# A hybrid decoder block on 8 cores: the first eight FFN input tiles transposed by DMA, the loads of w_down and of x's last eight tiles issued in the FFN

## The chip, the cores and the metric

One Trainium2 chip, all 8 cores. Each core computes one batch element of 2048 tokens on its own; the cores do not talk to each other. The metric is the device time in microseconds of the slowest core.

## The reference

One decoder block in float32. 16 meta tokens are put in front of x. Then, with `D_MODEL` 1024, sequence 2048, `D_FF` 2816:

```
xn  = rms_norm(h, pre_mix_norm)
mix = mixer(xn)                     # combined input projection, a 3-tap gated convolution group,
                                    # a 31-tap convolution with layer norm and silu, output projection w_out
h   = h + rms_norm(mix, post_mix_norm)
ff  = (silu(xn2 @ w_gate) * (xn2 @ w_up)) @ w_down      with xn2 = rms_norm(h, pre_ffn_norm)
h   = h + rms_norm(ff, post_ffn_norm)                   # the meta tokens are dropped
```

## The kernel before, in words

There is no scheduler: the order of every engine's instructions is written out by hand, and every dependence is a semaphore. TensorE (PE) is meant to run without a gap. The kernel has these stages: normalising and transposing x, the input projection with the convolutions, the output projection, the FFN in two halves (`hf` 0 and 1) of 1024 tokens, each with 22 steps f of gate and up matmuls and then 8 tiles of down matmuls.

The change is about the **output projection and the first FFN half**.

*Output projection.* 16 tiles i of 128 tokens (the loop with the `proj`-like matmuls at L659, 16 matmuls a tile into a pair of PSUM banks `bank_o(i)`). Each tile then goes through ScalarE and VectorE: `post_stats(i)` (ScalarE: two squares with sums at L873, a square root at L876), `post_norm(i)` (VectorE: sum L1145, reciprocal L1148, two scaled writes into `h` at L1151, which count up `s_post`). Only then is the bank pair free for a later tile. POOL waits for `s_post`, and adds x to `h[:, i, :]` by an accumulating DMA (L362, semaphore `d_h[i]`). At i = 4 to 11 the loop also forms the FFN input of tile i - 4: `xn2_norm(i - 4)` waits for `d_h[i - 4]` on ScalarE, takes the squares (L710) and a root (L712), and VectorE writes the bf16 tile `xn` (L915, L917; `s_fn`). In the old kernel PE transposes this tile through the identity at i = 6 to 13 (L462, 8 small matmuls, banks 6 and 7) and VectorE copies the result to `xn2T` (L1162). So banks 6 and 7 serve the transposes, and from tile 4 on the projection has three bank pairs.

*Queues.* POOL issues, in program order, the accumulating loads of x and 8 of the 22 loads of `w_down` (L370) as tiles finish, and after the last tile the FFN weight chunks (`load_chunk`, L259; a ring `wring` of 6 chunks, so three steps f) with one more `w_down` load after each up chunk (L375). Chunk n waits until chunk n - 6 has been used. SP issues the `y` tiles that layer norm produced (`unphase`, L422, semaphores `d_y`), then waits for all posts, reloads `gain_b` (L428), and later issues the DMA transposes of tiles 8 to 15 (L432), which is how the second FFN half already gets its input.

*Start of the FFN.* Step f has four groups of 8 matmuls (gate and up for each 512 tokens), q = 2f + t2. Group q = 0 needs the first tiles of `xn2T` and the post of tile 13; q = 2 needs the post of tile 15.

Of the kernel before, what the change touches and what calls it, by code (L numbers as in the profile page):

```python
# [7 lines left out]
BF16 = mybir.dt.bfloat16  # L8
# [6 lines left out]
NT = S // 128  # L15
# [9 lines left out]
NWR = 6  # L25
# [16 lines left out]
def build_nc():  # L42
# [145 lines left out]
    s_bvm, s_bgm = sem("s_bvm"), sem("s_bgm")  # L188
    s_l1, s_l2 = sem("s_l1"), sem("s_l2")
    s_bc, s_bh, s_bb = sem("s_bc"), sem("s_bh"), sem("s_bb")  # L190
    s_mix, s_tr2 = sem("s_mix"), sem("s_tr2")
    s_ba, s_bu, s_down = sem("s_ba"), sem("s_bu"), sem("s_down")

    s_gain, s_xsq, s_xln, s_xrs = sem("s_gain"), sem("s_xsq"), sem("s_xln"), sem("s_xrs")
# [9 lines left out]
    s_tap1, s_tap0 = sem("s_tap1"), sem("s_tap0")  # L204
    s_lsub, s_lmul = sem("s_lsub"), sem("s_lmul")
    s_psum, s_prs, s_post, s_res = sem("s_psum"), sem("s_prs"), sem("s_post"), sem("s_res")
    s_frs, s_fn, s_x2T, s_act = sem("s_frs"), sem("s_fn"), sem("s_x2T"), sem("s_act")

# [24 lines left out]


    def bank_o(i):
        return (2, 4, 0, 6)[i] if i < 4 else 2 * (i % 3)

    def adds(m):  # L240
        return 3 * (m // 4) + m % 4
# [4 lines left out]
    def ln_pieces(m):  # L246

        return range(max(0, (m - 4) * 16 // 12), max(0, (m - 3) * 16 // 12))

    def chunk_landed(eng, n):  # L250
        eng.wait_ge(d_w[n % NWR], 16 * (n // NWR + 1))
# [2 lines left out]
    def pool_prog(pool):  # L254
# [83 lines left out]
        for n in range(C_F + NWR):  # L338
# [12 lines left out]
            if n in (6, 8, 10, 11):  # L351
# [3 lines left out]
                pool.wait_ge(s_bg, NU)  # L355
                pool.dma_start(out=w_out[:, hh * 2:(hh + 1) * 2, :].rearrange("p k e -> p (k e)"),
                               in_=w_out_d[:, hh * 2 * D:(hh + 1) * 2 * D]).then_inc(d_wo, 16)
        f = 0
        for i in range(NT):

            pool.wait_ge(s_post, 2 * i + 2)
            pool.dma_start(out=h[:, i, :], in_=x_rows(x_v, i), accum_op=ALU.add).then_inc(d_h[i], 16)  # L362
            if i == 0:

                pool.wait_ge(s_yb, 32)
                pool.wait_ge(s_ya, 16)
                for j in range(NYB):
                    pool.wait_ge(d_y[j], 128)
            while f < (i + 1) // 2:
                pool.dma_start(out=w_down[:, f:f + 1, :], in_=w_down_v[:, f:f + 1, :]).then_inc(d_wd, 16)  # L370
                f += 1
        for n in range(C_F + NWR, len(chunks)):
            load_chunk(n)
            if n % 2 == 1 and f < NF:
                pool.dma_start(out=w_down[:, f:f + 1, :], in_=w_down_v[:, f:f + 1, :]).then_inc(d_wd, 16)  # L375
                f += 1


    def sp_prog(sp):
        def load_x(i):  # L380
            if i >= NXS:
                sp.wait_ge(s_xn, i - NXS + 2)
            sp.dma_start(out=ystage[:, i % NXS, :], in_=x_rows(x_v, i)).then_inc(d_x[i % NXS], 16)

        sp.dma_start(out=grow, in_=gains_d[0:1, :]).then_inc(d_ga, 16)
        sp.dma_start(out=meta_sb, in_=meta_d.rearrange("(t r) d -> r t d", r=NPH)).then_inc(d_meta, 16)
        for i in range(4):
            load_x(i)
        sp.dma_start(out=cw, in_=cw_d).then_inc(d_cw, 16)
        sp.dma_start(out=parT[:, :], in_=par_d).then_inc(d_par, 16)  # L390
# [36 lines left out]
        sp.wait_ge(s_post, 2 * NT)
        sp.dma_start(out=gain_b[:, :], in_=gains_d[3:4, :].partition_broadcast(128)).then_inc(d_gb, 16)  # L428

        def xn2_tr(i):  # L430
            sp.wait_ge(s_fn, i + 1)
            sp.dma_start_transpose(out=xn2T[:, :, (i - 8) * 128:(i - 7) * 128], in_=xn[i % 2][:, :]).then_inc(  # L432
                d_tr[i % 2], 16)

        sp.wait_ge(s_bu, 2 * NF)
        xn2_tr(8)
        xn2_tr(9)
        for i in range(NT):
            if 10 + i < NT:
                xn2_tr(10 + i)  # L440
            if i < NT - 1:
                sp.wait_ge(s_res, 2 * i + 2)
                sp.dma_start(out=x_rows(out_v, i), in_=h[:, i, :]).then_inc(d_out, 16)
            else:
                for dh in range(2):
                    sp.wait_ge(s_res, 2 * i + dh + 1)
                    sp.dma_start(out=x_rows(out_v, i)[:, dh * 512:(dh + 1) * 512],
                                 in_=h[:, i, dh * 512:(dh + 1) * 512]).then_inc(d_out, 16)
        sp.wait_ge(d_out, 16 * (NT + 1))


    def pe_prog(pe):
# [174 lines left out]
                    ln_sums(m - 1)  # L627


        def xn2_tr(i):  # L630
            pe.wait_ge(s_fn, i + 1)
            if i >= 2:
                pe.wait_ge(s_x2T, i - 1)
            else:
                pe.wait_ge(s_post, 8)
            transpose_tile(banks[6 + i % 2], xn[i % 2], 128, s_tr2)

        pe.wait_ge(d_wo, 64)
        for i in range(NT):
            if i % 4 == 0:  # L640
                pe.wait_ge(s_ya, 12 + i // 4 + 1)
                for lc in range(4):
                    pe.wait_ge(d_y[(i + lc) % NYB], 32 * (i // 4 + 1))
            if i >= 7:
                pe.wait_ge(s_post, 2 * (i - 3) + 2)
            elif i >= 4:
                pe.wait_ge(s_post, 2 * (i - 4) + 2)
            elif i == 0:
                pe.wait_ge(s_ca, 20)
            elif i == 1:  # L650
                pe.wait_ge(s_ya, 16)
            elif i == 2:
                pe.wait_ge(s_cact, 20)
            else:
                pe.wait_ge(s_msq, NG)
                pe.wait_ge(s_var, NG)
            for dh in range(2):
                for k in range(KD):
                    mm = pe.matmul(banks[bank_o(i) + dh][:, :], y[:, k, i * 128:(i + 1) * 128],  # L659
                                   w_out[:, k, dh * 512:(dh + 1) * 512], start=(k == 0), stop=(k == KD - 1))  # L660
                mm.then_inc(s_mix, 1)
            if 6 <= i <= 13:
                xn2_tr(i - 6)

        for hf in range(2):
            for f in range(NF):
# [3 lines left out]
                for t2 in range(2):  # L672
                    n = 2 * (hf * NF + f) + t2
                    q = 2 * f + t2
                    if hf == 0 and q < 4:
                        pe.wait_ge(s_x2T, 8)
                        pe.wait_ge(s_post, 2 * NT if q >= 2 else 2 * (NT - 2))
                    elif hf == 1 and q < 4:
                        pe.wait_ge(d_tr[0], 32 * t2 + 32)
                        pe.wait_ge(d_tr[1], 32 * t2 + 32)  # L680
                        pe.wait_ge(s_post, 2 * (NT + 8) if q >= 2 else 2 * (NT + 6))
# [26 lines left out]
    def act_prog(act):  # L708
# [170 lines left out]
        def xn2_norm(i):  # L879
            act.wait_ge(d_h[i], 16)  # L880
            if i >= 10:
                act.wait_ge(d_tr[i % 2], 16 * (i // 2 - 4))
            elif i >= 2:
                act.wait_ge(s_tr2, i - 1)
            norm_stats(i, h[:, i, :], xn[i % 2][:, :], 128, F_SS + i, F_STD + i, s_fsq, s_fstd)


        act.wait_ge(s_bb, 16)
        act.wait_ge(s_ya, 16)
        act.wait_ge(s_lmul, 16)  # L890
        act.wait_ge(s_yb, 32)
        for i in range(NT):
            post_stats(i, bank_o(i), h[:, i, :], M_SH, M_ST, M_STD)
            if 4 <= i < 12:
# [17 lines left out]
    def dve_prog(dve):  # L912
# [240 lines left out]
                                         op1=ALU.mult).then_inc(s_post, 1)  # L1153

        def xn2_norm(i):
            norm_apply(i, h[:, i, :], xn[i % 2][:, :], 128, F_STD + i, F_RS + i, gain_a[:, :], s_fstd, s_frs, s_fn)

        def xn2_copy(i):
            j = i % 8
            dve.wait_ge(s_tr2, i + 1)  # L1160
            tp = banks[6 + i % 2][:, :].bitcast(BF16).rearrange("p (k t) -> p k t", k=KD)
            dve.tensor_copy(xn2T[:, :, j * 128:(j + 1) * 128], tp[:, :, :]).then_inc(s_x2T, 1)  # L1162

        dve.wait_ge(d_gb, 16)
        dve.wait_ge(d_ga, 32)
        for i in range(NT):
            post_norm(i, bank_o(i), h[:, i, :], M_SH, M_ST, M_STD, M_RS)
            if 4 <= i < 12:
                xn2_norm(i - 4)
            if 6 <= i <= 13:  # L1170
                xn2_copy(i - 6)
        for hf in range(2):
            for q in range(2 * NF):
                n = 2 * NF * hf + q
# [76 lines left out]
```

## Time and profile before

| | |
|---|---|
| median of 3 runs | 717.89 us (717.39 to 721.8) |
| the profiled execution: its own time / its span | 720.64 us / 719.1 us (core 0, the slowest) |
| cores | 711.1 to 719.1 us, granted TensorE clock 0.992 to 0.998 |
| PE busy | 698.0 us (97%) |
| VectorE, ScalarE busy | 288.8 us (40%), 232.7 us (32%) |
| chain that ended last, by engine | PE 84%, DMA 7%, DVE 3%, issue 3%, ACT 2% |

Busy time is the union of an engine's instruction times; PE is the matmul part of TensorE, PEld its weight loads, DVE VectorE, ACT ScalarE, POOL GpSimd, SPq the sequencer of SP that issues DMAs. L numbers are lines of the kernel. Times of rows count from the start of the span of core 0.

### The profile page before, as it was taken

The numbers are of one execution on the slowest core, as the hardware profiler recorded it, in microseconds if no ns is written. First come the engines' busy times: TensorE is split into PE (matmuls) and PEld (weight loads), VectorE is DVE, ScalarE is ACT, GpSimd is POOL, SyncE is SP. The second block draws the span as 40 slices with busy tenths as digits, with TensorE's granted clock in tenths as the row PEclk, the third lists the DMA queues.
The fourth block names the chain that finished last, engine by engine and source line by source line (L and its number), as shares of the span: only waits on it lengthen the run. The fifth ranks groups of instructions, "written<-read, shape, count | busy, mean of one in ns | idle before, by whom it ended". The sixth has DMA issues, their size and how long they took to land.

```text
span 719.1 us, 11489 instructions; the slowest of 8 cores (711.1 to 719.1 us)
## 1 busy us (share of the span) xinstructions
PE 698.0 (97%) x3889; PEld 328.4 (46%) x3889; DVE 288.8 (40%) x492; ACT 232.7 (32%) x520; POOL 131.7 (18%) x257
## 2 busy tenths in 40 slices
PE   6798999999999999999999999999999999999996
PEld 3454554544445444444444444444444444444442
DVE  3456734788867841221112344423111221113332
ACT  5436544564566531111111333212111111112111
POOL 3254751110113232222111100001111111000000
PEclk9999999999999999999999999999999999999999
DMA  7999773555439999777754543314455455301111
GB/s 169 197 236 222 163 164 91 104 96 102 72 70 189 197 172 176 117 113 120 116 82 70 87 89 88 88 59 87 74 74 80 70 86 75 44 0 59 60 58 58
DMA packets 51469, 76.86 MB, mean 107 GB/s; under 512 B 14147, under 2 KB 26563, under 8 KB 51412
## 3 DMA queue, kind: packets, MB, share of 16 engines
q0 software_dynamic: 23648, 48.97, 42.2%
q1 hardware_dynamic: 27764, 27.16, 14.2%
q8 instruction: 32, 0.52, 0.3%
q14 instruction: 25, 0.20, 0.1%
HBM read 90.92 MB, written 8.39 MB: 138 GB/s over the span
## 4 chain that ended last, share of the span: by engine, by line
PE 84%; DMA 7%; DVE 3%; issue 3%; ACT 2%; SPq 0%; DVEq 0%; POOL 0%; ACTq 0%; POOLq 0%
PE bank L455 58%; PE bank L703 21%; DMA sb_w_out<-w_in 3%; PE bank L532 2%; DMA sb_wr<-w_up 2%; DMA sb_y<-x 2%; ACT sb_xn L710 1%; DMA sb_h<-x 1%; PE bank L659 1%; ACT sb_h L873 1%; PE bank L462 1%; DVE sb_xn2T L1162 1%; DVE sb_h L1151 0%; DVE sb_sq L1077 0%; DVE sb_xn L917 0%
## 5 line engine op out<-in xcount | busy, mean ns | idle before, releaser
L455 PE MATMUL bank<-sb_xn2T,sb_wr 128*128 128x512 bf16 x1408 | 304.4, 379 | 0.3 <-DMA sb_wr<-w_up 0.3
L455 PEld LDWEIGHTS bank<-sb_xn2T,sb_wr 128*128 128x128 bf16 x1408 | 137.7, 98 | 166.6 <-issue 0.7
L1180 DVE TENSOR_TENSOR sb_actb<-bank,sb_sring 128x512 bf16<-128x512 f32 x88 | 60.9, 692 | 238.6 <-PE bank L455 237.2
L703 PE MATMUL bank<-sb_w_down,sb_actb 128*128 128x512 bf16 x704 | 152.3, 379 | 0.0
L902 ACT ACTIVATE sb_sring<-bank 128x512 f32<-128x512 f32 x88 | 52.5, 597 | 243.6 <-PE bank L455 243.6
L703 PEld LDWEIGHTS bank<-sb_w_down,sb_actb 128*128 128x128 bf16 x704 | 68.9, 98 | 83.1
L455 PE MATMUL bank<-sb_xnT,sb_wr 128*128 128x512 bf16 (+1 forms) x448 | 85.9, 349 | 0.0
L259 POOL DMA_DIRECT2D sb_wr<-w_gate x44 | 23.2, 528 | 275.0 <-PE bank L455 270.2
L455 PE MATMUL bank<-sb_xnT,sb_w_out 128*128 128x512 bf16 x256 | 58.9, 379 | 1.2 <-DVE sb_xnT L948 1.2
L455 PEld LDWEIGHTS bank<-sb_xnT,sb_wr 128*128 128x128 bf16 x448 | 38.7, 98 | 44.7 <-issue 0.8
L659 PE MATMUL bank<-sb_w_out,sb_y 128*128 128x512 bf16 x256 | 56.7, 379 | 0.1
L873 ACT ACTIVATE sb_sq_junk<-bank 128x512 bf16<-128x512 f32 x32 | 19.1, 596 | 108.5 <-PE bank L703 108.5
L314 POOL DMA_DIRECT2D sb_g4mem<-sb_gt x64 | 33.6, 531 | 27.5 <-DVE sb_gt L977 24.4
L659 PEld LDWEIGHTS bank<-sb_w_out,sb_y 128*128 128x128 bf16 x256 | 24.7, 98 | 28.6 <-issue 0.3
L455 PEld LDWEIGHTS bank<-sb_xnT,sb_w_out 128*128 128x128 bf16 x256 | 23.5, 97 | 28.5 <-issue 3.5
L259 POOL DMA_DIRECT2D sb_wr<-w_up x44 | 23.2, 528 | 64.6 <-PE bank L455 64.1
L1123 DVE TENSOR_TENSOR sb_t_tok<-bank,sb_gain_b 128x512 f32<-128x512 f32 x32 | 22.0, 688 | 28.5 <-ACT sb_sq_junk L873 28.2
L1130 DVE TENSOR_TENSOR sb_stats<-sb_stats 128x1 f32<-128x1 f32 x16 | 2.6, 160 | 61.1 <-ACT sb_sq_junk L873 61.1
L1139 DVE SCALAR_TENSOR_TENSOR sb_h<-sb_t_tok,sb_stats,sb_h 128x512 f32<-128x512 f32 x32 | 22.6, 748 | 2.8 <-DVE sb_stats L1134 2.8
L1151 DVE SCALAR_TENSOR_TENSOR sb_h<-bank,sb_stats,sb_gain_b 128x512 f32<-128x512 f32 x32 | 22.6, 746 | 1.7
L731 ACT ACTIVATE sb_zb<-sb_y 128x1024 bf16<-128x1024 f32 x16 | 16.9, 1055 | 18.5 <-DMA sb_y<-x 18.3
L362 POOL DMA_DIRECT2D sb_h<-x x16 | 13.5, 847 | 45.6 <-DVE sb_h L1151 45.6
(103 smaller groups left out, 463.2 us busy)
## 6 DMA issues: line engine op xcount, KB each, us to landing
sb_wr<-w_gate POOLq DMA_DIRECT2D x44, 256.0 KB, 3.6
sb_wr<-w_up POOLq DMA_DIRECT2D x44, 256.0 KB, 4.9
sb_y<-x SPq DMA_DIRECT2D x16, 512.0 KB, 11.5
sb_h<-x POOLq DMA_DIRECT2D x16, 512.0 KB, 10.0
out<-sb_h SPq DMA_DIRECT2D x15, 512.0 KB, 2.6
sb_w_down<-w_down POOLq DMA_DIRECT2D x22, 256.0 KB, 7.0
sb_g4mem<-sb_gt SPq DMA_DIRECT2D x64, 67.0 KB, 3.4
sb_g4mem<-sb_gt POOLq DMA_DIRECT2D x64, 67.0 KB, 3.5
```

What stands on the lines that cost most here:

```text
L259: pool.dma_start(out=wring[n % NWR][:, :, :].rearrange("p k e -> p (k e)"), in_=chunks[n][0]).then_inc(d_w[n % NWR], 16)
L314: pool.dma_start(out=g4_rows(m % NRG, 1, sh), in_=gt[m % NRG][:, 1, sh:sh + GSW]).then_inc(d_g4b[m % NRG], 16)
L455: mm = pe.matmul(bank[:, 0:ncol], w[:, k, :], src[:, k, col0:col0 + ncol], start=(k == 0), stop=(k == KD - 1))
L659: mm = pe.matmul(banks[bank_o(i) + dh][:, :], y[:, k, i * 128:(i + 1) * 128], w_out[:, k, dh * 512:(dh + 1) * 512], start=(k == 0), stop=( ...
L703: mm = pe.matmul(banks[bank_d(g) + dh][:, :], actb[:, f, j * 128:(j + 1) * 128], w_down[:, f, dh * 512:(dh + 1) * 512], start=(f == 0), st ...
L731: act.activation(out=junk_x, in_=ystage[:, i % NXS, :], func=AF.Square, accum_out=scol(X_SS + i)).then_inc(s_xsq, 1)
L873: act.activation(out=dst[:, dh * 512:(dh + 1) * 512], in_=banks[bank0 + dh][:, :], func=AF.Square, accum_out=scol(SH + 2 * i + dh)).then_i ...
L902: act.activation(out=sring[n % 2][:, :], in_=bank_a(n)[:, :], func=AF.Silu).then_inc(s_silu, 1)
L1123: dve.tensor_tensor(out=t1_tok[:, cols], in0=banks[bank0 + dh][:, :], in1=gain_b[:, cols], op=ALU.mult).then_inc(s_post, 1)
L1139: dve.scalar_tensor_tensor(out=h[:, i, cols], in0=t1_tok[:, cols], scalar=scol(G_RS + i), in1=h[:, i, cols], op0=ALU.mult, op1=ALU.add).th ...
L1151: dve.scalar_tensor_tensor(out=dst[:, dh * 512:(dh + 1) * 512], in0=banks[bank0 + dh][:, :], scalar=scol(RS + i), in1=gain_b[:, dh * 512:( ...
L1180: dve.tensor_tensor(out=actb[:, f, t2 * 512:(t2 + 1) * 512], in0=bank_u(n)[:, :], in1=sring[n % 2][:, :], op=ALU.mult).then_inc(s_act, 1)
```

## The change

The FFN input of tiles 0 to 7 is no longer transposed by PE and copied by VectorE. SP issues eight DMA transposes instead, after it has waited for `d_h[0]` to `d_h[7]`; each then waits for its tile's `s_fn`. The tile is written to `xn2_home(i)`, one of the last 8 slots of `w_down`, so the eight tiles have a place of their own; ScalarE therefore waits, ahead of the first tile of the output projection, for all of `d_y`. The four bank pairs now all serve the projection. POOL's first loop loads x for tiles 0 to 7 only; x for tiles 8 to 15 and all of `w_down` are issued among the FFN weight chunks: behind the up chunk of step u, two `w_down` loads when u is even, one `w_down` load and one tile of x when u is odd. The first two FFN groups wait for the transposes of tiles 0 to 3 and 4 to 7.

```diff
     def bank_o(i):
-        return (2, 4, 0, 6)[i] if i < 4 else 2 * (i % 3)
+        return (2, 6, 4, 0)[i % 4]
+    def xn2_home(i):
+        return w_down[:, NF - 8 + i, :] if i < 8 else xn[i % 2][:, :]
...
-        for i in range(NT):
+        def load_h(i):
             pool.wait_ge(s_post, 2 * i + 2)
             pool.dma_start(out=h[:, i, :], in_=x_rows(x_v, i), accum_op=ALU.add).then_inc(d_h[i], 16)
+        def load_down(f):
+            if f == 0:
                 pool.wait_ge(s_yb, 32)
...
+            if f == NF - 8:
+                for t in range(2):
+                    pool.wait_ge(d_trh[t], 64)
+            pool.dma_start(out=w_down[:, f:f + 1, :], in_=w_down_v[:, f:f + 1, :]).then_inc(d_wd, 16)
+        for i in range(8):
+            load_h(i)
+        i, f = 8, 0
         for n in range(C_F + NWR, len(chunks)):
             load_chunk(n)
+            u, last = (n - C_F - NWR) // 2, n % 2 == 1
+            for _ in range(2 - u % 2 if last else 0):
+                if f < NF:
+                    load_down(f)
+                    f += 1
+            if last and u % 2 == 1 and i < NT:
+                load_h(i)
+                i += 1
...
+        for i in range(8):
+            sp.wait_ge(d_h[i], 16)
+        for i in range(8):
+            sp.wait_ge(s_fn, i + 1)
+            sp.dma_start_transpose(out=xn2T[:, :, i * 128:(i + 1) * 128], in_=xn2_home(i)).then_inc(d_trh[i // 4], 16)
...
-            if i >= 7:
-                pe.wait_ge(s_post, 2 * (i - 3) + 2)
-            elif i >= 4:
+            if i >= 4:
                 pe.wait_ge(s_post, 2 * (i - 4) + 2)
...
-            if 6 <= i <= 13:
-                xn2_tr(i - 6)
...
-                        pe.wait_ge(s_x2T, 8)
+                        pe.wait_ge(d_trh[t2], 64)
...
         act.wait_ge(s_yb, 32)
+        for j in range(NYB):
+            act.wait_ge(d_y[j], 128)
...
-            if 6 <= i <= 13:
-                xn2_copy(i - 6)
```

## Rows read from the trace of the kernel before

**Rows 1.** Spans and granted TensorE clock of two cores.

```profile
core 0: 719.1 us, clock 0.998
core 2: 715.6 us, clock 0.997
```

**Rows 2.** PE in time: start us, length us, engine, line, operation, count.

```profile
196.36 24.34 PE L659 MATMUL bank<-sb_w_out,sb_y 128*128 128x512 bf16 x112
220.53 0.61 PE L462 MATMUL bank<-sb_ident_b,sb_xn 128*128 128x128 bf16 x8
220.98 3.62 PE L659 MATMUL bank<-sb_w_out,sb_y 128*128 128x512 bf16 x16
224.44 0.61 PE L462 MATMUL bank<-sb_ident_b,sb_xn 128*128 128x128 bf16 x8
...
256.36 20.88 PE L455 MATMUL bank<-sb_xn2T,sb_wr 128*128 128x512 bf16 x96
277.51 22.82 PE L455 MATMUL bank<-sb_xn2T,sb_wr 128*128 128x512 bf16 x105 [0.27 <-DMA sb_wr<-w_up]
```

**Rows 3.** VectorE in time, in the output projection.

```profile
207.03 1.41 DVE L1151 SCALAR_TENSOR_TENSOR sb_h<-bank,sb_stats,sb_gain_b 128x512 f32<-128x512 f32 x2
...
220.79 1.41 DVE L1151 SCALAR_TENSOR_TENSOR sb_h<-bank,sb_stats,sb_gain_b 128x512 f32<-128x512 f32 x2
...
224.39 1.41 DVE L1151 SCALAR_TENSOR_TENSOR sb_h<-bank,sb_stats,sb_gain_b 128x512 f32<-128x512 f32 x2
...
225.97 1.28 DVE L917 SCALAR_TENSOR_TENSOR sb_xn<-sb_h,sb_stats,sb_gain_a 128x1024 bf16<-128x1024 f32 x1
...
228.59 1.41 DVE L1151 SCALAR_TENSOR_TENSOR sb_h<-bank,sb_stats,sb_gain_b 128x512 f32<-128x512 f32 x2
...
232.79 1.41 DVE L1151 SCALAR_TENSOR_TENSOR sb_h<-bank,sb_stats,sb_gain_b 128x512 f32<-128x512 f32 x2
```

**Rows 4.** Groups by line, 196.36 to 256.36 us: busy us, mean ns.

```profile
L1162 DVE COPY sb_xn2T<-bank 128x1024 bf16<-128x1024 bf16 x8 | 5.5, 684 | 0.0
```

**Rows 5.** ScalarE in time: its first work on tile 0.

```profile
203.55 0.60 ACT L873 ACTIVATE sb_h<-bank 128x512 f32<-128x512 f32 x1
```

**Rows 6.** SP's queue: the last issues of L422, and their landing.

```profile
202.09 2.57 SPq L422 DMA_DIRECT2D sb_y<-sb_g4mem  x4
DMA to landing us min/median/max: 2.5/2.6/2.6
```

**Rows 7.** PE in time, early in the kernel: an idle stretch.

```profile
29.76 0.34 PE L514 MATMUL bank<-sb_xnT,sb_w_out 128*128 128x16 bf16 x8 [2.22 <-DMA sb_w_out<-w_in]
29.96 1.89 PE L455 MATMUL bank<-sb_xnT,sb_w_out 128*128 128x512 bf16 x8
```

**Rows 8.** Line L362: from issue to landing of the 16 loads of x.

```profile
DMA to landing us min/median/max: 6.7/10.0/12.9
```

**Rows 9.** SP's transposes L432: two in time, and the landing of all eight.

```profile
412.26 1.36 SPq L432 DMA_TRANSPOSE sb_xn2T<-sb_xn  x1
414.07 1.24 SPq L432 DMA_TRANSPOSE sb_xn2T<-sb_xn  x1
DMA to landing us min/median/max: 3.0/3.2/4.2
```

**Rows 10.** POOL in time, in the first FFN half.

```profile
264.03 0.53 POOL L259 DMA_DIRECT2D sb_wr<-w_up  x1 [1.17 <-PE bank L455]
...
311.01 0.53 POOL L259 DMA_DIRECT2D sb_wr<-w_gate  x1 [4.13 <-PE bank L455]
...
317.92 0.53 POOL L259 DMA_DIRECT2D sb_wr<-w_gate  x1 [4.13 <-PE bank L455]
```

**Rows 11.** Stretches of core 0; last three columns: clock, DMA share, GB/s.

```profile
215.00:250.00 35.00, 34.47 (x206) 16.99 (x205) 28.24 (x56) 22.29 (x68) 10.43 (x14) 1.00 1.06 192
277.00:290.00 13.00, 12.73 (x60) 5.71 (x59) 2.77 (x4) 1.89 (x4) 2.64 (x5) 1.00 1.06 176
305.00:360.00 55.00, 55.00 (x257) 24.91 (x256) 11.07 (x16) 9.55 (x16) 12.65 (x24) 1.00 0.78 115
```

More of the change, by code:

```diff
@@ L190, in build_nc @@
     s_bc, s_bh, s_bb = sem("s_bc"), sem("s_bh"), sem("s_bb")
-    s_mix, s_tr2 = sem("s_mix"), sem("s_tr2")
+    s_mix = sem("s_mix")
     s_ba, s_bu, s_down = sem("s_ba"), sem("s_bu"), sem("s_down")
@@ L206, in build_nc @@
     s_psum, s_prs, s_post, s_res = sem("s_psum"), sem("s_prs"), sem("s_post"), sem("s_res")
-    s_frs, s_fn, s_x2T, s_act = sem("s_frs"), sem("s_fn"), sem("s_x2T"), sem("s_act")
+    s_frs, s_fn, s_act = sem("s_frs"), sem("s_fn"), sem("s_act")
+    d_trh = [sem("d_trh%d" % t) for t in range(2)]
     chunks = []
@@ L357, in pool_prog @@
                                in_=w_out_d[:, hh * 2 * D:(hh + 1) * 2 * D]).then_inc(d_wo, 16)
-        f = 0
-        for i in range(NT):
+        def load_h(i):
             pool.wait_ge(s_post, 2 * i + 2)
             pool.dma_start(out=h[:, i, :], in_=x_rows(x_v, i), accum_op=ALU.add).then_inc(d_h[i], 16)
-            if i == 0:
+        def load_down(f):
+            if f == 0:
                 pool.wait_ge(s_yb, 32)
@@ L368, in pool_prog @@
                     pool.wait_ge(d_y[j], 128)
-            while f < (i + 1) // 2:
-                pool.dma_start(out=w_down[:, f:f + 1, :], in_=w_down_v[:, f:f + 1, :]).then_inc(d_wd, 16)
-                f += 1
+            if f == NF - 8:
[5 more added lines that the diff above has]
+        i, f = 8, 0
         for n in range(C_F + NWR, len(chunks)):
             load_chunk(n)
-            if n % 2 == 1 and f < NF:
-                pool.dma_start(out=w_down[:, f:f + 1, :], in_=w_down_v[:, f:f + 1, :]).then_inc(d_wd, 16)
-                f += 1
+            u, last = (n - C_F - NWR) // 2, n % 2 == 1
[6 more added lines that the diff above has]
+                i += 1
     def sp_prog(sp):
@@ L431, in xn2_tr @@
             sp.wait_ge(s_fn, i + 1)
-            sp.dma_start_transpose(out=xn2T[:, :, (i - 8) * 128:(i - 7) * 128], in_=xn[i % 2][:, :]).then_inc(
+            sp.dma_start_transpose(out=xn2T[:, :, (i - 8) * 128:(i - 7) * 128], in_=xn2_home(i)).then_inc(
                 d_tr[i % 2], 16)
@@ L627, in pe_prog @@
                     ln_sums(m - 1)
[L630 to L636, printed above, removed]
         pe.wait_ge(d_wo, 64)
@@ L650, in pe_prog @@
             elif i == 1:
[L651 to L654, printed above, removed]
                 pe.wait_ge(s_msq, NG)
                 pe.wait_ge(s_var, NG)
+            elif i == 2:
+                pe.wait_ge(s_ya, 16)
+            else:
+                pe.wait_ge(s_cact, 20)
             for dh in range(2):
@@ L882, in xn2_norm @@
                 act.wait_ge(d_tr[i % 2], 16 * (i // 2 - 4))
-            elif i >= 2:
-                act.wait_ge(s_tr2, i - 1)
-            norm_stats(i, h[:, i, :], xn[i % 2][:, :], 128, F_SS + i, F_STD + i, s_fsq, s_fstd)
+            norm_stats(i, h[:, i, :], xn2_home(i), 128, F_SS + i, F_STD + i, s_fsq, s_fstd)
         act.wait_ge(s_bb, 16)
@@ L1155, in xn2_norm @@
         def xn2_norm(i):
[L1156 to L1162, printed above, removed]
+            norm_apply(i, h[:, i, :], xn2_home(i), 128, F_STD + i, F_RS + i, gain_a[:, :], s_fstd, s_frs, s_fn)
         dve.wait_ge(d_gb, 16)
```

## The prediction

> **What bounds the kernel now.** I read the spans of the cores first [rows 1]: the clock is full, core 0 ends last, 3.5 us behind the next. The page gives PE 97% busy, so only time on PE, or a gap in it, counts. Then PE in time around the change [rows 2]. The first seven tiles of the output projection run without a gap: 112 matmuls from 196.36 to 220.53 us, 0.2158 us each. All 256 would take 55.25 us; the stage lasts from 196.36 to 256.36, 60.00 us. The eight transposed tiles take 0.44 to 0.45 us of PE each (220.53 to 220.98, 224.44 to 224.88), 3.56 us. What is left, 60.00 - 55.25 - 3.56 = 1.19 us, is waiting for banks. VectorE in time says why [rows 3]: with the copy in the loop, posts follow each other every 4.20 us (228.59 to 232.79), while a tile with its transposes asks PE for only 3.45 + 0.45 = 3.90. Before the first copy the distance was 3.60 (220.79 to 224.39).
>
> **Part 1, what PE no longer does.** 64 transposes go: -3.56 us. The 1.19 us of bank waits go too, if nothing comes in their place. VectorE also loses eight copies of 0.68 us [rows 4]; its cadence falls to 3.60, a little above PE's 3.45, but the projection has four bank pairs and needs the post of tile i - 4, not i - 3, so this is checked below. Ceiling of the gain: 4.75 us, 0.66%.
>
> **Part 2, the new wait of ScalarE.** ScalarE now waits for the last `y` transfer before it touches tile 0. It began at 203.55 [rows 5]. SP issued the last four transfers from 202.09 to 204.66, the last of them at about 204.1, and they landed 2.6 us after issue [rows 6]: 206.7. So ScalarE starts 3.2 us later, and everything behind it on ScalarE and VectorE moves by 3.2: the posts, and POOL's loads of x. The post of tile 0 ended at 207.03 + 1.41 = 208.44 [rows 3]; it becomes 211.6. PE wants tile 4 at 196.36 + 64 x 0.2158 = 210.2. That is a **new stall of 1.4 us**. Bounds: 0 if the last transfer lands 1.7 us sooner than that, 2.3 us if a semaphore round and a landing each cost half a microsecond more. It should not cost clock: after an idle of 2.22 us the next 8 matmuls took 1.89 us, full rate [rows 7].
>
> From there: the posts of tiles 5 to 11 end at 222.20 + 3.2 = 225.4 and then every 3.60: 232.6 for tile 7, 247.0 for tile 11. PE wants tile 9 at 228.9 (needs 225.4) and tile 15 at 249.6 (needs 247.0). It never waits again; the margin shrinks from 3.5 to 2.6 us. The projection ends at 196.36 + 55.25 + 1.4 = 253.0 instead of 256.36: **-3.3 us**. The FFN's first group needs the post of tile 13; two more cadences after 247.0 are at most 254.2, and without `xn2_norm` the distance is that of the early tiles, 2.14, behind one last long one: 247.0 + 3.6 + 2.1 = 252.7. Just in time; 0 to 1.2 us of stall, I take 0.
>
> **Part 3, the transposes on SP.** They are queued behind `unphase` and ahead of the `gain_b` reload, which nobody needs before the end of the first half. SP's waits hold nothing else up. x's eighth tile: POOL issues it at 232.7; loads of x landed after 6.7 to 12.9 us [rows 8], the long ones in a queue filled by `w_down` too. Now only x is loaded, one tile each 3.6 us, so I take the first one's order, 7.9: 240.6. By then the normed tiles 0 to 4 are waiting; tile 7 is written at 247.0 + 1.46 = 248.5 (the distance of L917's end, 227.25, to the post before it, 225.80) [rows 3]. The tightest pair of transposes in the trace is issued 1.81 us apart, the second before the first had landed (each 3.3 us after issue; the issue itself 1.24 to 1.36) [rows 9]. At 1.81: tile 3 is issued at 246.0 and lands at 249.3, needed at 253.0; tile 7 is issued at 253.3 and lands at 256.6, needed at 253.0 + 3.45 = 256.5. At 1.36, the issue's own length, tile 7 lands at 253.4. Cost 0, nearly without margin at the slow end; if x lands after 10.4 us and the spacing is 1.81, 2.6 us. What hides the transposes is the rest of the projection.
>
> A rule of the Trainium skill speaks against this part: in "VectorE: DVE Perf Modes", section "The three transpose paths", a 128x128 bf16 block takes 390 ns on TensorE and 1309 ns by the DMA crossbar, and its table for kernel authors says to use TensorE where a PSUM destination will do. Taken per block, 64 blocks would be 84 us by an estimate from that page. This trace disagrees: a whole tile of eight blocks landed in 3.0 to 4.2 us [rows 9], and PE spends 0.45 us, not 3.1, on eight.
>
> **Part 4, the loads that move into the FFN.** A step f lasts 6.91 us (311.01 to 317.92) [rows 10]. In two steps, 13.82 us, POOL now issues 4 weight chunks, 3 of `w_down` (0.262 MB each) and one tile of x (0.524 MB): 2.36 MB, 171 GB/s. Rates under a full queue [rows 11]: 192 GB/s when x is in the mix, 176 with weights alone. At these: 7 x 1.49 + 2.73 = 13.2 us, just below 13.82: full, but no growing backlog. The other bound is the unsaturated row: three loads a step at share 0.78, 1.80 us each; then 7 x 1.80 + 2.73 = 15.3 us, 1.5 us too much every two steps, 11 us over the 15 steps. An up chunk may land 13.2 us after its issue before PE waits (264.03 to 277.26, which cost 0.27) [rows 2, 10]; with the usual 5 us, 8 us of backlog are free, so up to 3 us of stall. I take the saturated rows, since this is that state: 0. The old 0.27 us stall, from the backlog of the projection, goes: the queue is empty when the FFN starts. POOL's issue time (0.53 us each, at most 4 in 6.91 us) is hidden.
>
> **Sum.** -3.56 - 1.19 + 1.4 - 0.27 = -3.6 us for core 0 of the profiled execution: 720.64 becomes about 717.0. This core had bank waits and the 0.27; a core with no bank wait gains 3.56 - 1.4 = 2.2 at the least. The profiled execution is 2.75 us above the median of the runs. Against the median I take 3.2: **714.7 us**. About 1% (7 us) is what a measurement here tells from no change; this gain is 0.45%.
>
> **Rivals.**
> - *The transposes go one at a time, each after the last has landed* (slower). For it: the pair in the trace overlaps by 1.6 us only, and no row shows more than two in a row. Against: that pair's second landed 3.3 us after its issue, not later than the first. At 3.2 us each from 240.6, tile 3 lands at 253.4 and tile 7 at 266.2, needed at 256.9: 0.4 + 9.3 us of stall, -3.6 + 9.7 = +6.1: 724 us. It decides above 2.0 us a tile; at 2.45 it has eaten the gain. Chance 0.12. The per-block figure of the Trainium skill's "VectorE: DVE Perf Modes", section "The three transpose paths", would be its extreme form; the landings above leave that form no chance.
> - *DMA becomes the bound in steps 8 to 15.* Part 4's upper bound, 3 us of waits for up chunks: 718 us, no gain; on a core with slower HBM a few more. For it: demand is 97% of the best mixed rate. Against: the saturated rows carried this much, and two kinds of load take turns. Chance 0.18.
> - *ScalarE's new wait costs nothing, or all cores had bank waits* (better): the whole 4.75 us and the 0.27: 713. Chance 0.08.
> - *The change does not take PE time off at all:* excluded by the rows; the 64 instructions are gone from its queue.
>
> **How the numbers follow.** Forecast (711.9 to 717, around 714.7): 0.62. With the DMA-bound and the better case the range 712.4 to 719.8 holds about 0.82; the serial case stays outside. Faster by over 1% (below 710.7) is beyond the ceiling and needs an error of mine or a drift: 0.04. Slower by over 1% (above 725.1) needs serial transposes at their longer landing, 4.2 us: 0.07. Within 1%: 0.89.
>
> **What would show it.** PE in time: 64 matmuls of L659, a gap of 1 to 2 us before tile 4, then 192 without a gap, no L462 after x's tiles, and the first FFN group 56 to 57 us after the stage's start. ScalarE's first L873 some 3 us after its last L829, released by a `y` transfer. VectorE's posts 3.6 us apart. Eight L432 issues 1.2 to 1.9 apart, the last landed before the second FFN group. In the FFN, DMA share near 1 for 15 steps and no PE wait on the weight ring. Wrong it would be if PE waits at the start of the FFN for `d_trh`, or for w_up around steps 8 to 15.

## The result and the profile after

The changed kernel takes 716.37 us in the median of 22 runs, the kernel before 718.54 us; the ratio is 0.9972, 95% interval 0.9961 to 0.9983. Runs in which the cores of one die were slower at a lower clock are left out of the ratios and of every median below, and without them these two are 716.21 and 718.19 us. Two later series of runs gave 0.9984 (0.9967 to 1.0001) and 0.999 (0.9974 to 1.0006), whose intervals reach 1. So the change is worth 1 to 2 us; 3.2 were forecast.

The profiled execution of the changed kernel took 716.11 us; its slowest core is now core 1:

```profile
core 0: 711.0 us, clock 0.998
core 1: 714.6 us, clock 0.995
```

PE in time on core 1, around the output projection (as [rows 2]; L667 was L659, L473 was L455):

```profile
194.99 13.98 PE L667 MATMUL bank<-sb_w_out,sb_y 128*128 128x512 bf16 x64
210.90 41.60 PE L667 MATMUL bank<-sb_w_out,sb_y 128*128 128x512 bf16 x192 [1.94 <-DVE sb_h L1156]
252.34 47.86 PE L473 MATMUL bank<-sb_xn2T,sb_wr 128*128 128x512 bf16 x221
```

It has the forecast shape: 64 matmuls, a gap before tile 4, 192 matmuls without a gap, no transposes, no wait at the start of the FFN or in it. From its first matmul to the FFN's first the projection takes 57.35 us on this core, 56.97 to 57.35 on the eight, 57.18 on average. In the execution of before it took 58.82 to 60.00, 59.39 on average. The difference, 2.2 us, accounts for the gain of the medians, 2.0. In both executions the slowest core is also the one that began this stage last: the cores begin it at 189.1 to 196.4 us, a wider spread than the change is worth. The gap is ScalarE's new wait; ScalarE in time on core 1, its last y work and its first on tile 0 (as [rows 5]), and SP's last y transfer from issue to landing (as [rows 6]):

```profile
200.94 1.09 ACT L834 ACTIVATE sb_g4mem<-sb_sq,sb_parT 128x256 bf16<-128x256 f32 x2 [0.30 <-DVE sb_sq L1085]
205.87 0.60 ACT L878 ACTIVATE sb_h<-bank 128x512 f32<-128x512 f32 x1 [3.85 <-DMA sb_y<-sb_g4mem]
```

```profile
L435 SPq DMA_DIRECT2D sb_y<-sb_g4mem x1: 1577/1577/1577, 202.7 to 202.7; - x1
DMA to landing us min/median/max: 3.1/3.1/3.1
```

The posts then follow 3.61 us apart (as [rows 3]), and SP's eight transposes start 43 us after the projection's first matmul:

```profile
225.11 1.41 DVE L1156 SCALAR_TENSOR_TENSOR sb_h<-bank,sb_stats,sb_gain_b 128x512 f32<-128x512 f32 x2
228.72 1.41 DVE L1156 SCALAR_TENSOR_TENSOR sb_h<-bank,sb_stats,sb_gain_b 128x512 f32<-128x512 f32 x2
```

```profile
238.31 10.89 SPq L444 DMA_TRANSPOSE sb_xn2T<-sb_w_down  x8
```

```profile
L444 SPq DMA_TRANSPOSE sb_xn2T<-sb_w_down x8: 1256/1276/1343, 238.3 to 247.9; - x8
DMA to landing us min/median/max: 3.1/3.2/3.3
```

They are issued 1.4 us apart on average ((247.9 - 238.3) / 7), the last at 247.9, which puts its landing at 251.2 at the latest; PE wants it at 252.34 + 3.45 = 255.8. In the FFN the moved loads fill the DMA engines, in the columns of [rows 11], and up chunks still land in time (line L263 from 258 to 400 us, where 13.2 us is the limit):

```profile
238.00:245.00 7.00, 7.00 (x35) 3.13 (x32) 5.79 (x13) 5.00 (x16) 0.00 (x0) 1.00 0.81 149
290.00:320.00 30.00, 30.00 (x141) 13.60 (x139) 6.22 (x9) 4.78 (x9) 9.19 (x16) 1.00 1.07 172
```

```profile
DMA to landing us min/median/max: 3.4/6.0/7.7
```

### The profile page after: what moved, and what is told of

Same layout as the page of the kernel before. It is cut to its first block, busy times and chain, and to the rows that moved or that the text cites. A ratio compares the mean times of both kernels' runs of the same rounds, so it can differ in the third digit from the quotient of the medians.

```text
span 714.6 us, 11351 instructions; the slowest of 8 cores (708.4 to 714.6 us)
## 1 busy us (share of the span) xinstructions
PE 693.8 (97%) x3825; PEld 324.7 (45%) x3825; DVE 283.4 (40%) x484; ACT 232.4 (33%) x520; POOL 133.7 (19%) x257
## 4 chain that ended last, share of the span: by engine, by line
PE 87%; DMA 5%; DVE 3%; issue 2%; ACT 1%; SPq 1%; POOL 0%; DVEq 0%; ACTq 0%; POOLq 0%
PE bank L473 58%; PE bank L708 21%; PE bank L667 6%; DMA sb_w_out<-w_in 2%; DMA sb_y<-x 1%; PE bank L550 1%; DMA sb_g4mem<-sb_gt 1%; DVE sb_xn L943 1%; SPq L418 1%; DMA sb_y<-sb_g4mem 0%; PE bank L480 0%; DVE sb_sq L1082 0%; POOL sb_g4mem L318 0%; DVE sb_gt L982 0%; ACT sb_zb L770 0%
## 5 line engine op out<-in xcount | busy, mean ns | idle before, releaser
L473 PE MATMUL bank<-sb_xn2T,sb_wr 128*128 128x512 bf16 x1408 | 304.2, 379 | 0.0
L473 PEld LDWEIGHTS bank<-sb_xn2T,sb_wr 128*128 128x128 bf16 x1408 | 137.8, 98 | 166.1
L708 PEld LDWEIGHTS bank<-sb_w_down,sb_actb 128*128 128x128 bf16 x704 | 68.9, 98 | 83.0
L473 PE MATMUL bank<-sb_xnT,sb_wr 128*128 128x512 bf16 (+1 forms) x448 | 85.9, 349 | 0.0
L263 POOL DMA_DIRECT2D sb_wr<-w_gate x44 | 23.4, 532 | 286.7 <-PE bank L473 286.7
L473 PE MATMUL bank<-sb_xnT,sb_w_out 128*128 128x512 bf16 x256 | 58.9, 379 | 1.2 <-DVE sb_xnT L953 1.1
L473 PEld LDWEIGHTS bank<-sb_xnT,sb_wr 128*128 128x128 bf16 x448 | 38.7, 97 | 44.7 <-issue 0.8
L667 PE MATMUL bank<-sb_w_out,sb_y 128*128 128x512 bf16 x256 | 55.6, 379 | 1.9 <-DVE sb_h L1156 1.9
L667 PEld LDWEIGHTS bank<-sb_w_out,sb_y 128*128 128x128 bf16 x256 | 25.0, 98 | 32.4 <-issue 2.4
L473 PEld LDWEIGHTS bank<-sb_xnT,sb_w_out 128*128 128x128 bf16 x256 | 23.5, 97 | 28.5 <-issue 3.5
L263 POOL DMA_DIRECT2D sb_wr<-w_up x44 | 23.2, 528 | 65.3 <-PE bank L473 65.3
L844 ACT ACTIVATE sb_tmpB<-sb_xn,sb_parT 128x256 f32<-128x256 bf16 x32 | 14.5, 499 | 22.2 <-DVE sb_y L1113 22.2
L736 ACT ACTIVATE sb_zb<-sb_y 128x1024 bf16<-128x1024 f32 x16 | 16.9, 1055 | 13.2 <-DMA sb_y<-x 12.9
```

The costliest lines, as they stand in the source:

```text
L263: pool.dma_start(out=wring[n % NWR][:, :, :].rearrange("p k e -> p (k e)"), in_=chunks[n][0]).then_inc(d_w[n % NWR], 16)
L473: mm = pe.matmul(bank[:, 0:ncol], w[:, k, :], src[:, k, col0:col0 + ncol], start=(k == 0), stop=(k == KD - 1))
L708: mm = pe.matmul(banks[bank_d(g) + dh][:, :], actb[:, f, j * 128:(j + 1) * 128], w_down[:, f, dh * 512:(dh + 1) * 512], start=(f == 0), st ...
L736: act.activation(out=junk_x, in_=ystage[:, i % NXS, :], func=AF.Square, accum_out=scol(X_SS + i)).then_inc(s_xsq, 1)
```

## The experiments

Twelve kernels were timed, in three series of four, each series beside the kernel before. The changed kernel itself is in the first series (with the moved wait, the transposes put back and the early loads) and in the third (with the moved wait again, early `w_down` and the longer gap). Each is a variant of the changed kernel if nothing else is said. The texts that are set off were written before the runs; what they name a call is a series here.

### The changed kernel again

> The changed kernel itself, timed beside the others of this call. Every theory expects the ratio already measured, about 0.997 of the kernel before (2 us faster).

Median 717.44 us, ratio 0.9984. On two of its eight cores the matmuls behind the gap took longer. PE in time and stretches of time (columns of [rows 11], the third last is the granted clock as a share of 2.4 GHz) on core 7:

```profile
195.87 13.98 PE L667 MATMUL bank<-sb_w_out,sb_y 128*128 128x512 bf16 x64
211.88 43.29 PE L667 MATMUL bank<-sb_w_out,sb_y 128*128 128x512 bf16 x192 [2.04 <-DVE sb_h L1156]
255.01 1.24 PE L473 MATMUL bank<-sb_xn2T,sb_wr 128*128 128x512 bf16 x5
```

```profile
211.00:213.00 2.00, 1.12 (x5) 0.56 (x6) 1.50 (x5) 1.22 (x6) 0.70 (x1) 0.91 0.00 0
213.00:215.00 2.00, 2.00 (x7) 0.62 (x6) 1.50 (x5) 1.22 (x6) 0.75 (x2) 0.50 0.13 8
215.00:217.00 2.00, 2.00 (x8) 0.83 (x7) 1.50 (x5) 1.18 (x5) 0.74 (x2) 0.74 0.88 117
```

The 192 matmuls last 43.29 us instead of 41.60: behind the gap the clock was at 1.2 GHz for a while (0.50 from 213 to 215 us), and this costs 1.69 us on top of the gap's 2.0.

### The wait moved to where it is needed

```diff
         act.wait_ge(s_yb, 32)
-        for j in range(NYB):
-            act.wait_ge(d_y[j], 128)
...
         def xn2_norm(i):
             act.wait_ge(d_h[i], 16)
+            if i == 0:
+                for j in range(NYB):
+                    act.wait_ge(d_y[j], 128)
```

> The changed kernel, but ScalarE waits for the y transfers only ahead of xn2_norm(0), its first write into the slots of w_down, and no longer ahead of tile 0. My theory (the gap of PE before tile 4, 1.6 to 2.1 us on the changed kernel's cores, comes from this wait alone): the gap goes, posts start 3.3 us earlier, 1.6 to 2 us faster than the changed kernel, ratio about 0.9945 to the kernel before. Rival (the gap would be there anyway, or the time comes back at the FFN's start through the transposes or the post of tile 13): same as the changed kernel, 0.997.

Median 713.5 us, ratio 0.993 (0.9904 to 0.9956), 3.9 us below the changed kernel of the same series. PE in time on core 0; the other seven look the same, 55.25 or 55.26 us each:

```profile
194.26 55.42 PE L667 MATMUL bank<-sb_w_out,sb_y 128*128 128x512 bf16 x256
249.51 12.68 PE L473 MATMUL bank<-sb_xn2T,sb_wr 128*128 128x512 bf16 x58
```

256 matmuls in one piece: the wait alone makes the gap, nothing comes back later, and the rival falls. But 3.9 us is about twice what was expected from the gap. This was run again:

> The version with ScalarE's wait for the y transfers ahead of xn2_norm(0) again, on this chip. It was 0.993 of the kernel before, 4 us faster than the changed kernel, of which the gap explains 1.9. My theory (gap, and now and then 1.7 us for the clock on the core that is then the slowest): 2.5 to 4 us faster than the changed kernel of this call, ratio 0.991 to 0.994, and no lower clock in the output projection on any core. Rival (the first measurement was lucky, the gap is all): 1.9 us, ratio 0.995.

> The changed kernel again, as the measure for this call: ratio 0.997 to 0.998 of the kernel before, and a lower clock behind the gap before tile 4 on 0 to 3 of the 8 cores.

714.50 us, ratio 0.9941 (0.9918 to 0.9965), against 716.55 us, 0.999, for the changed kernel in the same series: 2.1 us. The medians of the slowest core scatter (3.9, 2.1); by the ratios it is 0.5% both times, 3.5 to 3.9 us. The span averaged over the eight cores and over the same runs is steadier: it falls by 2.9 us (712.85 to 709.91) and by 2.3 us (712.48 to 710.21). The stage shows why: in the profiled executions it averages 57.80 and 57.98 us over the cores of the changed kernel, against 55.25 here, 2.5 and 2.7 us less. 2.1 us of either is the gap. The rest is the clock: no core of the moved wait's two profiled executions had a lower clock in this stage; of the changed kernel's, cores 4 and 7 had it in the first series and cores 1, 3 and 5 in the third. So on the average core nothing is left to explain; how much of it the slowest core shows differs from run to run, and the second difference of medians, 2.1 us, falls short of the 2.5 to 4 expected and lies nearer to the rival's 1.9. **This version beats both kernels.**

### The transposes' time put back on PE

```diff
+            if 6 <= i <= 13:
+                tp = banks[bank_o(i)][:, :].bitcast(BF16).rearrange("p (k t) -> p k t", k=KD)
+                for k in range(KD):
+                    pe.transpose(tp[:, k, :], ident_b[:, :], ident_b[:, :])
             for dh in range(2):
```

> The changed kernel with 8 x 8 transposes of the identity put back on PE at tiles 6 to 13, into the bank that the tile's matmuls overwrite; their result is used by nobody. My theory (what the change saves is PE's own time, 0.445 us a tile): 3.6 us slower than the changed kernel, less what falls into waits; ratio about 1.002 to the kernel before. Rival (the gain is the fourth bank pair and the missing copies, the transposes were half hidden): 1 to 2 us slower, ratio about 0.999.

Median 719.99 us, ratio 1.0017 (0.9998 to 1.0035): 2.5 us above the changed kernel of its series. On the slowest core, core 0, the gap is 1.57 us and the stage lasts from 193.85 to 254.41, 60.56 us; the changed kernel's core 0 with a gap of 1.55 took 56.97. That is 3.59 us for 64 transposes, in the stage what was forecast (3.56). In the medians less of it is seen, and 3.1 us in the span averaged over the eight cores (712.85 to 715.90); in part this will be the clock, which was lower on one core here and on two of the changed kernel of this series. The rival, half-hidden transposes, falls by the stage. PE in time on core 0, here and then in the changed kernel:

```profile
193.85 13.98 PE L671 MATMUL bank<-sb_w_out,sb_y 128*128 128x512 bf16 x64
209.40 7.07 PE L671 MATMUL bank<-sb_w_out,sb_y 128*128 128x512 bf16 x32 [1.57 <-DVE sb_h L1160]
216.30 0.61 PE L668 MATMUL bank<-sb_ident_b 128*128 128x128 bf16 x8
216.75 3.62 PE L671 MATMUL bank<-sb_w_out,sb_y 128*128 128x512 bf16 x16
...
254.41 7.93 PE L473 MATMUL bank<-sb_xn2T,sb_wr 128*128 128x512 bf16 x36
```

```profile
191.75 13.98 PE L667 MATMUL bank<-sb_w_out,sb_y 128*128 128x512 bf16 x64
207.28 41.60 PE L667 MATMUL bank<-sb_w_out,sb_y 128*128 128x512 bf16 x192 [1.55 <-DVE sb_h L1156]
248.72 13.54 PE L473 MATMUL bank<-sb_xn2T,sb_wr 128*128 128x512 bf16 x62
```

### ScalarE's wait alone, in the kernel before

```diff
         act.wait_ge(s_yb, 32)
+        for j in range(NYB):
+            act.wait_ge(d_y[j], 128)
         for i in range(NT):
             post_stats(i, bank_o(i), h[:, i, :], M_SH, M_ST, M_STD)
```

> The kernel before with ScalarE's wait for d_y alone. My theory: a gap of PE of 1.5 to 2 us before tile 4 as in the changed kernel, and with only three bank pairs the later bank waits do not shrink: 2 to 3 us slower than before; where the gap also makes the clock fall, as on two cores of one execution of the changed kernel, 1.7 us more on such a core. Ratio 1.003 to 1.006. Rival (the gap takes the place of the bank waits that the kernel before had, 1.2 us): 0.5 to 1 us slower, ratio 1.001.

Median 721.63 us against 718.41, ratio 1.0054 (1.0033 to 1.0074). Gaps of 1.63 to 2.25 us before tile 4 on all cores; on cores 4, 5 and 6 the matmuls behind it stretched by the same 1.69 us (12.2 us for 48 instead of 10.52). The stage averages 62.5 us over the eight cores, 3.1 more than before, so the gap did not take the place of the bank waits, and the rival falls. The shift also reaches the FFN: the slowest core, core 2, waits for an up chunk where the same core of before did not wait there; probably because x's loads came later into a full queue, which no run shows by itself. PE in time on it:

```profile
213.14 10.52 PE L659 MATMUL bank<-sb_w_out,sb_y 128*128 128x512 bf16 x48 [1.67 <-DVE sb_h L1153]
...
281.87 58.44 PE L455 MATMUL bank<-sb_xn2T,sb_wr 128*128 128x512 bf16 x270 [1.67 <-DMA sb_wr<-w_up]
```

### A longer gap

```diff
         for j in range(NYB):
             act.wait_ge(d_y[j], 128)
+        act.wait_ge(d_ga, 32)
+        act.activation(out=h[:, 1, :], in_=gain_a[:, :], func=AF.Copy).then_inc(s_long, 1)
+        act.wait_ge(s_long, 1)
```

> The changed kernel with one more ScalarE copy of 128 x 1024 (about 1.06 us) between its wait for the y transfers and tile 0, so PE's gap before tile 4 grows from 1.6 to 2.1 to about 2.7 to 3.2 us. My theory (a gap over about 2 us sometimes makes the granted clock fall to 1.2 GHz, and that costs 1.7 us more; seen on 2 of 8 cores of one execution of the changed kernel and on 3 of 8 with the wait in the kernel before): the clock falls on most cores here, so 1.1 us for the gap and 1 to 1.7 us more, 2.1 to 2.8 us slower than the changed kernel, ratio 1.000 to 1.002. Rival (the clock falls for another cause, not the gap): 1.1 us slower, and as few cores with the fall as before.

Median 719.68 us, ratio 1.0021 (1.0003 to 1.0038), 3.1 us above the changed kernel of the series, a little over the 2.8 expected; 2.3 in the span averaged over the eight cores. The gaps are 2.60 to 3.48 us, and the clock fell on five of eight cores, on core 0 like this:

```profile
212.48 43.29 PE L668 MATMUL bank<-sb_w_out,sb_y 128*128 128x512 bf16 x188 [2.60 <-DVE sb_h L1160]
```

On cores 3, 4 and 6 it did not fall, though their gaps were 3.32, 3.05 and 3.03 us. In the three profiled executions of the changed kernel the gaps of the five cores with the fall were 2.04, 2.08, 2.14, 2.14 and 2.29 us; 19 cores had none, 17 of them with gaps of 1.47 to 2.03, two with 2.11 and 2.15. So the fall is more frequent behind the longer gap (5 of 8, against 5 of 24 in the changed kernel), but not against the changed kernel's own gaps from 2.04 us up (5 of 7), and the length does not settle it. The rival, another cause than the gap, is not refuted by a count of 5 against the 3 cores of the same series. What speaks against it is that none of the 16 cores without a gap (the moved wait) had the fall.

### The transposes one at a time

```diff
             sp.dma_start_transpose(out=xn2T[:, :, i * 128:(i + 1) * 128], in_=xn2_home(i)).then_inc(d_trh[i // 4], 16)
+            sp.wait_ge(d_trh[i // 4], 16 * (i % 4 + 1))
```

> The changed kernel, SP waits for each transpose to land before it issues the next. On the changed kernel's core 0 the eight are issued from 234.4 to 244.2 us, 1.4 us apart, land 3.3 us after issue, and the FFN wants the last four at 252.2. My theory (their pipelining is what hides them): 8 x 3.4 = 27 us from 234.4, landing at 261 to 262, 9 to 10 us of PE idle, and an idle of that length costs clock as well: 10 to 12 us slower than the changed kernel, ratio 1.011 to 1.015. Rival (the landing time holds a fixed latency that a single one in flight does not pay in full, 2.2 us each): 0 to 1 us slower.

Median 726.03 us, ratio 1.0121 (1.0094 to 1.0147). The issues spread over 23.8 us instead of 10.9, and PE waits (core 5, SP and PE in time):

```profile
238.30 23.78 SPq L444 DMA_TRANSPOSE sb_xn2T<-sb_w_down  x8
```

```profile
252.03 3.62 PE L474 MATMUL bank<-sb_xn2T,sb_wr 128*128 128x512 bf16 x16
264.18 76.03 PE L474 MATMUL bank<-sb_xn2T,sb_wr 128*128 128x512 bf16 x342 [8.53 <-DMA sb_xn2T<-sb_w_down]
```

Behind the wait the matmuls begin at 1.2 GHz, as expected (granted clock 0.50 from 265 to 267 us): the 76.03 us of the row are 2.2 more than 342 x 0.2158. Over the eight cores the wait is 5.4 to 8.5 us. This is what the prediction's slower rival would have looked like, at 3.1 to 3.2 us a landing; the expectation's rival, 2.2 us each, falls. The overlap of the transposes is what hides them.

### The loads where they were, beside the transposes

```diff
-        for i in range(8):
-            load_h(i)
-        i, f = 8, 0
+        f = 0
+        for i in range(NT):
+            load_h(i)
+            while f < (i + 1) // 2:
+                load_down(f)
+                f += 1
```

with one `w_down` load behind each up chunk, as before.

> The changed kernel with all loads of x and the first 8 of w_down issued in the output projection again, so the DMA transposes run beside them. My theory: x's eighth tile lands 2 to 5 us later, the transposes (1.4 us apart on an idle queue) share the DMA engines with loads that fill them and take about twice as long; the last four land after 256 to 260 us, so PE waits 2 to 8 us at the start of the FFN: ratio 1.000 to 1.008. Rival (moving the loads was not needed, the transposes have priority enough): same as the changed kernel, 0.997.

Median 748.77 us, ratio 1.0411 (1.0368 to 1.0455): 31 us slower, four times my upper bound. On the slowest core, core 6, PE waits 32.4 us for the transposes. What PE waited for, the transposes' landing, and the stretches in which they are in flight:

```profile
PE bank L471 <- DMA sb_xn2T<-sb_w_down: 32.4, 1, 32.4
```

```profile
DMA to landing us min/median/max: 3.3/6.1/39.1
```

```profile
245.00:250.00 5.00, 5.00 (x25) 2.20 (x23) 3.68 (x10) 2.94 (x12) 1.72 (x3) 1.00 1.39 47
250.00:255.00 5.00, 0.29 (x2) 0.00 (x0) 3.21 (x7) 1.34 (x5) 2.75 (x4) 0.96 1.86 79
```

The share is above 1 while only 47 and 79 GB/s move. Two variants part the loads. With all 16 tiles of x early and `w_down` in the FFN:

> The changed kernel with all 16 tiles of x loaded in the output projection again, w_down still in the FFN. With both kinds beside them the transposes took 46 us instead of 11 on the slowest core, two of them landing after 23 and 39 us. Theory A (the accumulating loads of x are what a transpose gets on badly with): nearly the same as with both, 20 to 30 us slower than the changed kernel. Theory B (only the amount of queued traffic counts): x's eight tiles are 80% of the bytes queued, 8 x 2.7 = 22 us of work; the transposes share, 5 to 10 us slower. Theory C (the casting loads of w_down are the cause): 0 to 5 us slower.

Median 743.46 us, ratio 1.035; PE waits 24.6 us on the slowest core. And with 8 loads of `w_down` early, x's last tiles in the FFN:

> The changed kernel with 8 loads of w_down issued behind the posts of tiles 8 to 15 again, x's last eight tiles still in the FFN. With x's tiles beside them instead, the transposes made PE wait 24.6 us. Theory A (the accumulating loads of x are what a transpose gets on badly with): the eight casting loads cost 0 to 4 us against the changed kernel. Theory B (any queued traffic does it, by its amount: 8 x 1.5 = 12 us of work against 22 of x's tiles): 8 to 14 us slower than the changed kernel. Theory D (any other transfer in flight does it): 20 us and more.

Median 727.64 us, ratio 1.0135 (1.0089 to 1.0181), 10.0 us above the kernel before (717.66) and 11.1 above the changed one; PE waits 0.7 to 9.2 us by core. SP in time and the transposes' landing on the slowest core, core 5:

```profile
235.84 17.67 SPq L449 DMA_TRANSPOSE sb_xn2T<-sb_w_down  x8
```

```profile
DMA to landing us min/median/max: 4.8/6.8/12.8
```

So either kind does it, x's tiles more. Theory A, that the accumulating loads alone are the cause, falls with this last run, and so does theory D, 20 us and more; theory B has its bounds for `w_down` but missed x's tiles by a factor of three.

A plain sum, worked out after the runs, comes part of the way: what is queued beside the transposes must move too. From the first transpose's issue to PE's restart POOL's queue moved 1.82 MB with `w_down`, 4.04 with x and 4.95 with both, which at 176, 192 and 190 GB/s is 10, 21 and 26 us. The transposes add 11 us with `w_down`, where PE waits for all eight, and 7 us (5 x 1.4) with x and with both, where PE restarts on the first four and SP's queue had moved 1.31 MB, five tiles. Sums of 21, 28 and 33 us stand against 26.5 (235.84 to 262.31), 39.1 (238.52 to 277.58) and 43.0 (239.72 to 282.71). The 5 to 11 us on top go with stretches of a very low rate. With x early, the 39 us in 40 slices, and both queues in them (q1 is SP's, q0 POOL's: packets, MB, share of 16 engines), on core 2:

```profile
GB/s 189 180 156 182 79 197 92 158 156 21 25 196 252 198 209 171 177 200 201 205 201 201 205 201 167 187 188 212 211 18 33 25 25 26 24 25 30 25 22 203
...
q1 hardware_dynamic: 5234, 1.31, 68.9%
q0 software_dynamic: 1115, 4.04, 54.4%
```

For ten slices, about 10 us, hardly 25 GB/s move. What got slow is the transposes' own packets: beside x's tiles their time adds up to 68.9% of 39.1 us for 1.31 MB, 20.6 us a MB, against 5.4 us a MB in the changed kernel (core 1, 238.31 to 251.3 us: 88.0% for 2.10 MB), while POOL's queue took 5.3 us a MB. The two shares sum to more than 1, so these times overlap and include waiting. Why the packets wait, and why one transpose took 39.1 us, stays open.

### The moved loads in fewer steps

```diff
-            for _ in range(2 - u % 2 if last else 0):
+            for _ in range(2 if last else 0):
...
-            if last and u % 2 == 1 and i < NT:
+            if last and i < NT:
```

> The changed kernel, but behind each up chunk two loads of w_down and one tile of x, until none are left (8 steps with x, 11 with w_down). Theory of part 4 (rates of the saturated state, 1.49 us a weight load and 2.73 us a tile of x): 8.7 us of transfers in a step of 6.91, so 14 us of backlog after 8 steps against 8 us that are free: up chunks land after 13 us and more from step 6 on, PE waits 3 to 7 us in all, ratio 1.001 to 1.007. Rival (the DMA engines have room that the rows did not show): same as the changed kernel, 0.997 to 0.998.

Median 727.54 us, ratio 1.0131 (1.0108 to 1.0154). PE in time on the slowest core, core 7; the FFN starts at 251.10:

```profile
293.31 7.07 PE L473 MATMUL bank<-sb_xn2T,sb_wr 128*128 128x512 bf16 x32 [0.61 <-DMA sb_wr<-w_up]
302.00 7.07 PE L473 MATMUL bank<-sb_xn2T,sb_wr 128*128 128x512 bf16 x32 [1.63 <-DMA sb_wr<-w_up]
310.29 7.07 PE L473 MATMUL bank<-sb_xn2T,sb_wr 128*128 128x512 bf16 x32 [1.22 <-DMA sb_wr<-w_up]
319.80 7.07 PE L473 MATMUL bank<-sb_xn2T,sb_wr 128*128 128x512 bf16 x32 [2.44 <-DMA sb_wr<-w_up]
328.48 7.07 PE L473 MATMUL bank<-sb_xn2T,sb_wr 128*128 128x512 bf16 x32 [1.62 <-DMA sb_wr<-w_up]
338.46 1.77 PE L473 MATMUL bank<-sb_xn2T,sb_wr 128*128 128x512 bf16 x4 [2.92 <-DMA sb_wr<-w_up]
```

PE begins to wait at step 6, as expected. The five steps from there take 8.3 to 10.0 us, 9.0 on average ((338.46 - 293.31) / 5), where the forecast price was 8.7 (4 x 1.49 + 2.73). The six waits sum to 10.4 us here, 5.4 to 10.4 over the eight cores, not 3 to 7, and the ratio is above the 1.007 expected at most: I had counted the backlog to step 8, but PE still waits three steps later. The rival, free room, falls. By part 4's sum (13.2 us of transfers in 13.82) the changed kernel's own pattern has little to spare, and it has no such wait.

## Why the prediction was right, and where not

The likeliest case's path came true, and the measured time lies in its range. The gain was two thirds of what was forecast or less (2.0 us, by the later ratios 0.7 to 1.2, against 3.2): the bank waits were sized too large and the new gap too small, both in the same direction, and the cost in clock was left out.

- *PE's 64 transposes, -3.56 us.* Right: putting them back costs 3.59 us in the stage.
- *The bank waits, -1.19 us.* They do go. But 1.19 is core 0 of one execution; over the eight cores the projection took 59.39 us where 55.25 + 3.56 = 58.81 is free of waits, so 0.6 us. I had named the core without bank waits and set its 2.2 us as the least gain, then took a value near core 0's. The 0.27 us wait for an up chunk was core 0's alone too; it is gone.
- *The new gap, +1.4 us.* The mechanism was right, the term too small: the stage is 1.7 to 2.1 us longer than 55.25 in this execution, 1.9 on average (57.18 - 55.25). PE's idle time in it is 1.55 to 1.94 us, up to 2.29 in the later executions. The last y transfer took 3.1 us to land, not 2.6, and its issue was 1.58 us long, so ScalarE stood 3.85 us on core 1, where 3.2 were forecast. (By the prediction's own numbers, 211.6 against 210.2, the gap would have gone with a landing 1.4 us sooner, not 1.7.)
- *"It should not cost clock"* **was the step that failed.** One gap of 2.22 us with full rate behind it [rows 7] was no evidence that such a gap is free. The clock fell on none of 8 cores in the first profiled execution, on 2 in the second, on 3 in the third, at 1.69 us each; since the slowest core sets the time, this eats part of the gain. A quick sum: -3.56 - 0.58 + 1.93 = -2.2 us, near the 2.0 of the first measurement; with the fall on the slowest core -0.5. On the average core the later series agree: the stage is 1.6 and 1.4 us shorter than before (57.80 and 57.98 against 59.39), the span 1.3 and 1.4 us.
- *ScalarE and VectorE keep up at 3.60 a tile.* Right, 3.61, no second wait of PE.
- *The transposes are hidden.* Right, with more margin than I gave it: 1.4 us apart and not 1.81, the last landing 4.6 us before it is wanted. The Trainium skill's per-block price ("VectorE: DVE Perf Modes", "The three transpose paths") is again not what this trace shows: eight blocks landed in 3.1 to 3.3 us, and eight tiles went out in 10.9.
- *The moved loads fit.* Right at the saturated rates: share 1.07 at 172 GB/s, where 171 were asked; up chunks landed after 7.7 us at most on the slowest core, 9.3 on core 2. The bound of 1.80 us a load was not reached; the bunched loads, 9.0 us a step where 4 x 1.49 + 2.73 is 8.7, put the sum of the two prices right to 4%; neither is measured by itself.
- *The slower rival* did not occur, but its price was near: 9.7 us of waits forecast, 8.5 measured on the slowest core when forced, and 2.2 us for the clock that the forecast had at nothing; 724 us forecast, 726.03 measured.

What the prediction did not see is why the loads were moved: it treated them as neutral. Beside the transposes they cost 31 us, so this part carries the change. Whether moving them would gain anything in the kernel before was not run.

## What to carry to other kernels

A wait that protects a buffer belongs directly ahead of the first write into it; one loop earlier it cost a gap that ate about half of what the change saved (1.9 of 4.1 us). Before work moves from an engine to DMA, ask what else is queued while it must land: the issues of eight transposes spread over 11 us on a quiet queue, and over 18 to 46 us beside loads. And price a new PE gap with and without a fall of the clock, for the slowest of the cores.

## What the runs showed of the hardware that was not expected

- A PE gap of about 2 us in the middle of dense matmuls is sometimes followed by matmuls at 1.2 GHz, 1.69 us lost each time in the changed kernel and 1.3 to 1.7 us behind the longer gaps; behind 17 gaps of 1.47 to 2.03 us in the changed kernel it did not happen, behind 7 of 2.04 to 2.29 five times, behind 8 of 2.60 to 3.48 five times. In the variants it followed one gap of 1.96 us and two of 2.02 as well. The same kernel therefore differs from execution to execution and from core to core.
- DMA transposes beside loads from POOL's queue get very slow, one 39.1 us from issue to landing against 3.3 alone, and what gets slow beside x's accumulating loads is their own packets, 20.6 us a MB against 5.4. The Trainium skill's "DMA: Bandwidth & Descriptors", section "Rules for kernel authors", says that a transpose next to ordinary DMAs needs nothing. It stands in a row on serializing transposes of different queues, which no run here bears on; in time, having loads beside the transposes cost 11 to 31 us here.
- Alone on the queue, transposes of 128 x 1024 bf16 overlap: 1.4 us apart, each 3.1 to 3.3 us from issue to landing, and 3.2 us apart ((260.9 - 238.3) / 7) when each waits for the one before.
